# Expert mixer with a per-tile output stage beside it: other steps for TensorE's part of that stage

**Profiler page.** How to read it: one execution, slowest core, us unless ns; L and a number is a source line. 1 busy time by engine, 2 the same in 40 slices (tenths; PEclk the granted TensorE clock), 3 DMA queues, 4 the chain that set the end, 5 groups by cost and what they waited for, 6 DMA issues and landing times.

```text
span 3770.0 us, 33311 instructions
## 1 busy us (share of the span) xinstructions
PE 2271.3 (60%) x9714; PEld 768.3 (20%) x9714; DVE 2222.8 (59%) x5285; ACT 1162.7 (31%) x3659; POOL 1277.7 (34%) x1247
## 2 busy tenths in 40 slices
PE   7999934877456456345645634554563554457777
PEld 3555422445111011001101100110110111012221
DVE  4235133552767855865775586577568656855554
ACT  3122112431132332242232224223322422344443
POOL 0000011320144444444444444444444343444341
PEclk9899966998767577566756756675675667577888
DMA  3211027964399999999999999999999999999996
GB/s 103 69 52 57 20 67 248 331 231 159 136 421 421 421 418 421 414 415 421 416 410 417 421 410 409 421 420 411 416 422 408 420 420 419 407 401 417 420 415 251
DMA packets 214608, 1260.74 MB, mean 334 GB/s; under 512 B 27669, under 2 KB 30314, under 8 KB 79042
## 3 DMA queue, kind: packets, MB, share of 16 engines
q0 software_dynamic: 165008, 1147.82, 74.1%
q1 hardware_dynamic: 42122, 93.59, 7.1%
q10 hardware_dynamic: 7296, 17.21, 1.2%
HBM read 1238.80 MB, written 24.25 MB: 335 GB/s over the span
## 4 chain that ended last, share of the span: by engine, by line
DMA 39%; PE 15%; issue 7%; DVE 7%; ACT 6%; POOL 3%; ACTq 1%; DVEq 0%; SPq 0%; POOLq 0%
DMA ex_ring<-in_expert_uv,ex_idx_cur 37%; PE ex_acc L2652 6%; PE ex_pk L2314 4%; POOL ex_ring L2490 3%; DVE ex_ring L2600 2%; ACT ex_diag L2542 2%; ACT ex_coef L2536 2%; DMA ex_ring<-in_expert_uv,ex_idx_few 1%; PE ex_pt L1896 1%; PE ex_pk L2194 1%; PE ex_pk L1918 1%; PE ex_pk L2161 1%; ACT ex_act_out L2533 1%; DVE ex_work L2059 1%; PE ex_acc L2641 1%
## 5 line engine op out<-in xcount | busy, mean ns | idle before, releaser
L2600 DVE CUSTOM_DVE_ANT_0 ex_ring<-ex_ring,ex_rows 128x1024 f32<-128x1024 f32 x1056 | 1291.6, 1224 | 886.5 <-DMA ex_ring<-in_expert_uv,ex_idx_cur 851.6
L2490 POOL DMA_INDIRECT ex_ring<-in_expert_uv,ex_idx_cur x1024 | 1134.7, 1108 | 1656.2 <-PE ex_acc L2652 1337.5
L2652 PE MATMUL ex_acc<-ex_ring,ex_diag 128*32 128x512 f32 x4224 | 861.6, 888 | 1129.8 <-ACT ex_diag L2542 1129.6
L2533 ACT ACTIVATE ex_act_out<-ex_dots 128x2 f32<-128x2 f32 x528 | 107.3, 203 | 1711.0 <-DVE ex_dots L2600 1710.4
L2652 PEld LDWEIGHTS ex_acc<-ex_ring,ex_diag 128*32 128x32 f32 x4224 | 104.0, 128 | 1822.9 <-ACT ex_diag L2542 1756.6
L2542 ACT ACTIVATE ex_diag<-ex_pick_row,ex_coef 128x32 f32<-128x32 f32 x1056 | 282.2, 314 | 49.6 <-ACT ex_coef L2536 1.1
L2536 ACT ACTIVATE ex_coef<-ex_act_out,ex_gate_cur 128x1 f32<-128x1 f32 x1024 | 245.7, 287 | 16.8
L1918 PE MATMUL ex_pk<-ex_w,ex_aT 128*128 128x512 f32 x512 | 247.1, 624 | 0.5 <-DVE ex_aT L1967 0.5
L293 PE MATMUL pj_bank<-pj_aT,pj_wbuf 128*128 128x512 f32 x512 | 224.7, 594 | 0.4 <-ACT pj_aT L408 0.4
L2314 PE MATMUL ex_pk<-ex_w,ex_aT 128*128 128x512 f32 (+1 forms) x288 | 151.6, 675 | 27.9 <-issue 25.7
L1896 PE MATMUL ex_pt<-ex_wo,ex_aT 128*128 128x512 f32 x256 | 132.1, 660 | 5.4 <-ACT ex_aT L1932 5.4
(11 more groups left out here) (377 smaller groups left out, 2490.0 us busy)
## 6 DMA issues: line engine op xcount, KB each, us to landing
at_ring<-in_cache_kT POOLq DMA_DIRECT2D x64, 256.0 KB, 6.4
at_ring<-in_cache_kT SPq DMA_DIRECT2D x64, 256.0 KB, 9.1
at_ring<-in_cache_v SPq DMA_DIRECT2D x64, 256.0 KB, 8.8
at_ring<-in_cache_v POOLq DMA_DIRECT2D x64, 256.0 KB, 6.2
ex_ring<-in_expert_uv,ex_idx_cur POOLq DMA_INDIRECT x1024, 13.5
pj_wbuf<-in_w_in SPq DMA_DIRECT2D x6, 2048.0 KB, 8.5
ex_ring<-in_w_queryT ACTq DMA_DIRECT2D x4, 2048.0 KB, 23.6
pj_front<-in_x_all SPq DMA_DIRECT2D x8, 512.0 KB, 4.7
```

Of the source, the lines that this page charges most:

```text
L2490: pool.indirect_dma_start(ring[:, c % RING, :], None, t["expert_uv"], bass.IndirectOffsetOnAxis((idx_cur[k % 2] if k < LAST else idx_few)[ ...
L2533: act.activation(act_out[:, half, :], dots[:, half, :], ACT.Gelu).then_inc(gelu_done, 1)
L2600: dve.tensor_tensor_reduce(out=u, in0=u, in1=rows[:, j, :], scale=1.0, scalar=0.0, op0=ALU.mult, op1=ALU.add, accum_out=dots[:, q % HALVES ...
L2652: mm = pe.matmul(acc[n][quarter(j), :], diag[:, q % HALVES, p, :], ring[:, c % RING, D + n * 512:D + (n + 1) * 512], start=False, stop=las ...
```

**Old kernel.**

| | before |
|---|---|
| time, median of 3 runs | 3768.71 us (3767.94 to 3771.64) |
| the profiled execution's own time | 3771.64 us |
| its span in the profile | 3770.0 us |
| TensorE busy (share of span) | 2271.3 us (60%) |
| VectorE busy | 2222.8 us (59%) |
| ScalarE busy | 1162.7 us (31%) |
| GpSimd busy | 1277.7 us (34%) |
| DMA moved | 1260.74 MB, of which the expert gathers 1147.82 MB (the software queue) |
| calls of L2490, median from issue to landing | 13.5 us |

**Reference program.**

```python
h = h + concat([y_ssm, y_diff]) @ w_out
m = rmsnorm(h, g_ffn)
# peer, for each token: 8 heads x 16 experts are chosen of 128*128
u, vv = expert_u[idx], expert_v[idx]                    # (t, 8, 16, 1024) each
act = gelu(einsum('thkd,td->thk', u, m))
h = h + einsum('thk,thkd->td', g * act, vv)
# the output stage ("ends")
h = h + (p_l @ w_ple) * sigmoid(rmsnorm(h, g_ple) @ w_ple_gate)
y = rmsnorm(h, g_final)
```

**Change tried.** In TensorE's part of the output stage the eight transposes of a tile are issued in one step (before: four, a step, four), the 16 gate matmuls are issued three to a step (before: two), and the idle steps at the end grow from 1 to 5, so that a tile still has 17 steps.

```diff
@@ end_tensor @@
             for c in range(KT):
                 mm = pe.transpose(pt[c // 4][:, (c % 4) * P:(c % 4) * P + n], ex[j % 3][0:n, c * P:(c + 1) * P],
                                   ident[0:n, 0:n])
-                if c == 3:
-                    yield
             mm.then_inc(e_turned, 1)
             yield from pause(5)
             pe.wait_ge(e_taken_a, j + 1)
@@
                     if c == KT - 1:
                         mm.then_inc(gated, 1)
                     done += 1
-                    if done % 2 == 0:
+                    if done % 3 == 0:
                         yield
@@
                                    wp[:, c, half * 512:(half + 1) * 512], start=(c == 0), stop=(c == PLE // P - 1))
                 mm.then_inc(added, 1)
                 yield
-            yield from pause(SLOT - 16)
+            yield from pause(SLOT - 12)
```

**Effect.** Run time went up by 1.1%.

The changed kernel is slower: median 3810.66 us (3808.51 to 3820.09) against 3770.18 us, a ratio of 1.0106 with a 95% interval of 1.0093 to 1.0118, or about 40 us. The forecast was 3788 us, 3769 to 3804 us: the direction was right, but the measured time lies above the range, and the loss is twice as large.

A forecast was written before the change was run, and what follows sets the result against it. The prediction took the gathers on full DMA engines as the bound, with late ring refills losing 2.5 us in each of eight tiles: 3768.7 + 20 = 3789 us. It predicted 3788 us, between 3769 and 3804 us.

The forecast's parts named there:

- The waits ahead of the gates: TensorE, gates asked for one step earlier, in every other tile one pair earlier: VectorE's copy awaited about 7.3 us.
- The period of 6.4 us: TensorE's ring: six gate matmuls per pair of calls take about 5.4 + 1.0 = 6.4 us, before 4.62 us.
- the worst refill: Ring of gather buffers: TensorE's delay grows over two or three pairs to 10 to 11 us, in every tile.
- the loss per tile: Gather queue in the output stage: 2.5 us lost per ended tile, eight of them making 20 us.
- a reserve of 7.5 us: Gather queue: 12.3 us from issue to landing, 4 to 5 us needed anyway, so about 7.5 us of delay is borne.
- a loss of 1.9 us: Trace of the kernel before: where GpSimd was held 13.98 us, DMA share fell to 0.81 over 10 us.
- what a gather needs on an empty queue: Gather transfer: 4 to 5 us taken as needed in any case, out of about 12.3 us from issue to landing.
- The eighth tile: Last of the eight ended tiles: counted like the others, at 2.5 us lost.
- The issue to landing of 12.3 us: Gather in the kernel before: lands about 12.3 us after its issue, the start of the 7.5 us the queue can bear.

**Why the prediction had the direction and mechanism right and the size wrong.**

**The main cause of the outcome.** The ring of eight gather buffers is refilled late. TensorE now asks for its gate matmuls up to one pair of calls earlier, still further ahead of VectorE's copy of the turned rows, and as its instructions run in order, the ring's own matmuls stand behind that wait; then it frees a pair of buffers only each 6.34 us, where the DMA engines need a pair each 5.0 us. From the first gates on GpSimd is held for up to 11.8 us (8.1 before), and the DMA rate falls in each ended tile, in the sixth to 102 GB/s for 2.5 us and about 300 GB/s for 7.5 us more, instead of 421. From the first gate matmul to the end the changed kernel took 455.3 us in its profile against 417.3, so 38.0 us are lost in that stage. It is shown by one edit to the changed kernel: with the gate matmuls and what follows them in TensorE's part asked for four steps later, and all else kept, it took 3772.2 us, 0.9993 (0.9984 to 1.0003) of the kernel before, and the longest hold of GpSimd was 5.7 us.

**The waits ahead of the gates: right in six of eight tiles.** The prediction said that the wait for VectorE's copy grows from 2.3 to about 7.3 us in every other tile and stays in the others. Measured: 7.28, 7.84 and 7.27 us in three of them, 4.81, 4.96 and 4.79 us in the others. The first tile (3.59 us) and the last full one (4.68 us), whose steps begin at the start of a tile's calls, fell short of it.

**The period of 6.4 us: right.** Starts of six-matmul blocks lie 6.34 us apart. Together with the wait this made the worst refill 10 to 11 us late by the forecast; in the sixth ended tile the refills came 9.0, 10.4 and 11.7 us after their turn (3601.14, 3607.48 and 3613.82, against 3587.12 and 5.0 us per pair), at worst a little above it.

**The step that failed: the loss per tile, set at 2.5 us in each of eight tiles.** From first gate matmul to first gate matmul, against the kernel before, the changed kernel lost 7.4 us in the first tile, then 2.6, 2.4, 3.7, 3.9, 4.3 and 5.3 us: 29.4 us in seven tiles, 4.2 us in the mean. These things in the term were off:

- Its own parts gave more than it said: a delay of 10 to 11 us less a reserve of 7.5 us is 2.5 to 3.5 us, and the lower end was taken, beside a loss of 1.9 us read off a hold of 13.98 us in the kernel before.
- That reading took the DMA *share*, 0.81 over 10 us. The bytes of the same line, 311 GB/s against 421, say 2.6 us. While the queue is thin the share overstates the work: 0.90 stands beside 282 and 290 GB/s in the changed kernel.
- The worst delay was 11.7 us in the sixth tile and not 10 to 11.
- The reserve, the delay that the full queue covers, was set a little high. In the sixth tile the first refill came 9.0 us late, and the dot product that used it came 2.0 us late (at 3606.55, where 2.5 us after the one of 3602.09 was its turn), so 7.0 us were covered. Of what a gather needs on an empty queue, guessed at 4 to 5 us, the trace has 5.4 us (issued at 3601.14, used at 3606.55), and 6.6 us in the kernel with the gates one step earlier alone, where GpSimd's issue took 1.78 instead of 0.94 us. The Trainium skill, "DMA: Bandwidth & Descriptors", section "Anatomy of one DMA — SWDGE (gpsimd) path", fits a DMA issued from GpSimd by 2.0 us plus bytes over 436 GB/s; for 1 MB that is an estimate of 4.4 us. The gather of the trace took 1.0 us more.
- The first tile has no reserve. Just ahead of it both kernels hold GpSimd for 14.0 us and the queue runs dry (310 and 311 GB/s over 10 us). The kernel before then issues six gathers until the first gates hold it again, the changed one four, and at 3352.5 us it falls to 85 GB/s for 2.5 us. That this makes the 7.4 us is read from the rows and was not tried apart.

With 11.7 us late and 7.0 us covered the sum is 4.7 us for the sixth tile, of which 4.3 us were measured; this is a check of the size on one tile, not a rule that was tested.

**The eighth tile, taken as one like the others: wrong.** Its output stage runs beside the calls of the ninth, small tile, where the ring's own matmuls take 1.84 us per pair and not 1.0, in both kernels. The chain that ended last in the changed kernel (start us, us, what), and its busy time by stretch (window: us, PE, PEld, DVE, ACT, POOL, PEclk, DMA share, GB/s):

```profile
3717.11 1.84 PE ex_acc L2650 x8
3718.95 5.35 PE ex_pk L2312 x12
3724.29 1.84 PE ex_acc L2650 x8
3726.13 5.35 PE ex_pk L2312 x12
```

```profile
3710.00:3720.00 10.00, 8.17 (x17) 2.87 (x18) 5.74 (x11) 6.35 (x15) 0.77 (x1) 0.66 0.79 326
3720.00:3730.00 10.00, 10.00 (x28) 3.75 (x27) 4.82 (x8) 1.37 (x6) 4.17 (x4) 1.00 0.81 273
3730.00:3740.00 10.00, 10.00 (x34) 3.27 (x34) 3.35 (x5) 3.44 (x11) 1.94 (x3) 1.00 0.94 364
3740.00:3750.00 10.00, 5.00 (x24) 0.99 (x20) 3.69 (x7) 3.92 (x9) 8.17 (x7) 1.00 0.92 360
```

A pair is freed each 7.2 us against 5.0 us of arrivals (with four gate matmuls it is 3.63 + 1.84 = 5.5 us). By bytes (326, 273, 364 and 360 against 421) the four windows lost 8.6 us, twice the mean of the tiles before; from this tile's first gates to the last tile's the loss is 9.1 us. With the 29.4 us of the seven tiles and a tail 0.5 us shorter that makes the 38.0 us. The longer period does this only together with the early start: with the gates asked for four steps later a pair was freed each 7.2 us here as well, and the DMA engines still moved 417 to 425 GB/s from 3690 to 3720 us.

**What the two parts of the change cost.** With the transposes in one step alone, and so the gates one step earlier, the kernel took 1.0044 of the time before (17 us); with three gate matmuls per step alone 1.0033 (12 us); both 1.0106 (40 us). Where the gates no longer wait, neither the bigger bursts nor the joined transposes cost anything that the times show, as the kernel with the late start has both; it is with the wait ahead of them that the bigger bursts cost their 12 us. And no bigger burst is needed for the loss: with two matmuls per step as before, but asked for two steps earlier, TensorE stood 9.8 and 7.3 us in turn, GpSimd 13.1 us at a time, and the kernel took 1.0086 of the time before.

**What stays open.** The reserve is not one number. The issue to landing of 12.3 us that the forecast began from is one row; the median of the kernel before is 13.5 us. From delay less mean loss per tile it comes out at 5.7 us for the kernel with the gates one step earlier, about 6.3 us with two steps (10.3 us late), and about 7.4 us with three per step alone (8.9 us late at worst, 1.5 us lost), and the tiles of one kernel differ by more than that. The other loads and stores of the output stage, about 1.1 MB per tile from SyncE's queue, may fill the gap when it comes late in the step pattern; that was not tried.

**What to carry to other kernels.**

Where a saturated gather is fed from a ring, an engine's work beside it costs nothing only as long as the buffers come back in time: add up how late a refill comes at worst, the wait of the engine that frees the buffers and the blocks behind it, and compare it with the time from issue to landing less the time that one transfer needs on an empty queue; where the queue has just run dry, nothing is covered. A wait placed ahead of its data in an in-order engine delays everything behind it, so ask late rather than early: four steps later took the whole 40 us away. Judge a thin DMA queue by its bytes, not by its busy share, and look at each stage in which the pattern runs, since the room left for extra work was 5.0 less 1.0 us per pair in one and 5.0 less 1.84 us in the next.

**What the runs showed of the hardware.**

- With the gather queue running low, the mean busy share of the 16 DMA engines stayed at 0.90 to 1.07 while they moved 282 to 321 GB/s; with the queue full (3590 to 3600 us) it was 1.01 to 1.03 at 419 to 429 GB/s.
- GpSimd's issue of one gather took 0.94 us mostly, but up to 2.0 us at times, and in the one case compared the gather was usable later too (6.6 against 5.4 us from issue to use, with an issue of 1.78 against 0.94 us).
- TensorE's granted clock was at its lower level around a wait: 0.50 to 0.53 (1.2 GHz) in the windows from 3580 to 3597.5 us, of which TensorE was busy for 3.8 us in the first ten and stood from 3586.82 to 3591.61. The gate block behind the wait took 8.2 us for twelve instructions, against 5.35 us for the next twelve at 1.00, so 2.9 us more. The clock had been low before this wait began, and the kernel before pays for it as well (6.68 against 3.63 us for eight instructions). This fits with the Trainium skill, "TensorE: Matmul & The Clock Gate", section "What's actually happening", which has the idle engine at 1.2 GHz and the busy one at 2.4 GHz.
